# Attention of the first part: the order of scores, turns and products with v over the ten blocks, and in the drain

### What does this kernel compute?

```python
q, k, v, gate = qkv_gate(h, w_in)                     # h @ w_in, split
s = einsum(q, k) * HEAD_DIM ** -0.5 - slopes * dist   # then the band mask
m = max(max(s), sink)
p = exp(s - m)
denom = sum(p) + exp(sink - m)
o = einsum(p / denom, v)
y = (o * silu(gate)) @ w_out
```

### What was edited?

The items of the first part get tables of their own: which item has S, TR and PV behind which block. The first three items stay where they were. The last three of a group (items 3, 4, 5) stand one block later: S behind 10, 12 and 13, TR behind 12, 14 and 15, PV behind 13, 15 and 16. A new function, `spread`, writes the steps of a block in one order for all items: for the sample items the step SM used to come before OG, now OG comes first. The drain has six places instead of five, S of item 3 is in it, PLO stands behind SM and EX there, and the pieces of the output projection between the places are cut otherwise. Parts 1 to 3 are as before.

```diff
-            if drained:
-                out += gate_out + turn + low + soft + high + ex
-            elif a is not None and self.items[a]["sample"]:
-                out += turn + soft + gate_out + ex + high + low
-            else:
-                out += gate_out + turn + soft + high + ex + low
+            out += gate_out + turn + soft + high + ex + low
...
-        if p == 0:
-            places = {("q1", 1): 0, ("g0", 1): 1, ("g1", 0): 2, ("g1", 1): 3, ("kv", 1): 4, ("q0", 0): 5}
+        first_s = {5: 0, 7: 1, 8: 2, 10: 3, 12: 4, 13: 5}
+        first_tr = {7: 0, 9: 1, 10: 2, 12: 3, 14: 4, 15: 5}
+        first_pv = {8: 0, 10: 1, 11: 2, 13: 3, 15: 4, 16: 5}
...
+        def spread(a, b, c, evacs=(), before=(), split=()):
+
+            out = list(before)
+            if a is not None:
...
+                out.append(("S", a))
+            out += [("PV", c)] if c is not None else []
+            out += [("TR", b)] if b is not None else []
+            out += [e for e in evacs if e[0] == "E1"] + to_norm + [e for e in evacs if e[0] == "E2"] + list(split)
+            out += [("OG", c)] if c is not None else []
+            out += [("PH", b)] if b is not None else []
+            out += [("SM", a)] if a is not None else []
+            out += [("YH", c)] if c is not None else []
+            out += [("EX", a)] if a is not None else []
+            out += [("PLO", b)] if b is not None else []
+            out += [("YL", c)] if c is not None else []
+            to_norm[:] = [("SR", a)] if a is not None else []
+            return out
...
-        tail = [new[at] for (what, b), at in places.items() if what in ("kv", "q0")]
-        drain = [slot(a, drained=p == 0 and a != tail[0]) for a in tail + [None, None, None]]
-        plan = [(0, 0, 6), drain[0], (1, 0, 6), drain[1], (2, 0, 6), drain[2]]
         if p == 0:
-            plan += [(3, 0, 6), drain[3], (4, 0, 6), (0, 6, 7), drain[-1]]
+            i = sets[GROUPS - 1]
+            drain = [spread(i[3], i[2], i[1]), spread(i[4], None, i[2]), spread(i[5], i[3], None), spread(None, i[4], i[3]),
+                     spread(None, i[5], i[4]), spread(None, None, i[5])]
+            plan = [(0, 0, 6), drain[0], (1, 0, 6), drain[1], (2, 0, 6), drain[2], (0, 6, 7), (1, 6, 7), (2, 6, 7), drain[3],
+                    (3, 0, 7), drain[4], (4, 0, 7), drain[5]]
```

More of the change, by code:

```diff
@@ L389, in item, with slot @@
             return a
-        def slot(a, evacs=(), before=(), split=(), after=(), drained=False):
+        def slot(a, evacs=(), before=(), after=()):
             first, second = [e for e in evacs if e[0] == "E1"], [e for e in evacs if e[0] == "E2"]
@@ L400, in slot @@
             out += [("PV", c)] if c is not None else []
-            out += first + to_norm + second + list(split)
+            out += first + to_norm + second
             gate_out = [("OG", c)] if c is not None else []
@@ L418, in slot, with at_block @@
             return out
-        if p == 0:
-            places = {("q1", 1): 0, ("g0", 1): 1, ("g1", 0): 2, ("g1", 1): 3, ("kv", 1): 4, ("q0", 0): 5}
-        else:
-            places = {("q1", 0): 0, ("g0", 0): 1, ("g1", 0): 2, ("kv", 0): 3}
-        new = []
+        first_s = {5: 0, 7: 1, 8: 2, 10: 3, 12: 4, 13: 5}
+        first_tr = {7: 0, 9: 1, 10: 2, 12: 3, 14: 4, 15: 5}
+        first_pv = {8: 0, 10: 1, 11: 2, 13: 3, 15: 4, 16: 5}
+        sets = [[item(g, hp, t) for hp in range(2) for t in kinds] for g in range(GROUPS)] if p == 0 else []
+        def at_block(n, table):
+            for g in range(GROUPS):
+                if n - 10 * g in table:
+                    return sets[g][table[n - 10 * g]]
+        def spread(a, b, c, evacs=(), before=(), split=()):
+            out = list(before)
+            if a is not None:
+                if self.items[a]["tiles"][0] == 0 and (self.items[a]["g"], self.items[a]["hp"]) != (0, 0):
+                    out.append(("BI", p, self.items[a]["g"], self.items[a]["hp"]))
+                out.append(("S", a))
[11 more added lines that the diff above has]
+            return out
+        places = {("q1", 0): 0, ("g0", 0): 1, ("g1", 0): 2, ("kv", 0): 3}
+        new, block = [], 0
         s.append(("BI", p, 0, 0))
@@ L433, in attention @@
                     ("g1", ("ain", 1536 + 256 * g + P), "agate", ["E1", "E2"], dict(n=n + 4, g=g, i=1))):
-                if what == "q1":
+                if what == "q1" and p:
                     new = [item(g, hp, t) for hp in range(2) for t in kinds]
@@ L441, in attention @@
                     before = [("VT", p, g)] if (what, b) == (("q0", 0) if p else ("q1", 0)) else []
[L442 to L447, removed]
+                    if p == 0:
+                        s.extend(spread(at_block(block, first_s), at_block(block, first_tr), at_block(block, first_pv), [(e, u) for e in ks],
+                                        before, [("KS", p, g)] if (what, b) == ("q0", 0) else []))
+                        block += 1
+                        if leave:
+                            s.extend(leave.pop(0))
+                        continue
+                    after = [("KS", p, g)] if what == "kv" else []
+                    s.extend(slot(a, [(e, u) for e in ks], before, after))
                     if leave:
                         s.extend(leave.pop(0))
-        tail = [new[at] for (what, b), at in places.items() if what in ("kv", "q0")]
-        drain = [slot(a, drained=p == 0 and a != tail[0]) for a in tail + [None, None, None]]
-        plan = [(0, 0, 6), drain[0], (1, 0, 6), drain[1], (2, 0, 6), drain[2]]
         if p == 0:
-            plan += [(3, 0, 6), drain[3], (4, 0, 6), (0, 6, 7), drain[-1]]
-        else:
-            plan += [(3, 0, 4), drain[-1], (3, 4, 6), (0, 6, 7)]
-        plan += [(1, 6, 7), (2, 6, 7), (3, 6, 7)]
+            i = sets[GROUPS - 1]
[3 more added lines that the diff above has]
+                    (3, 0, 7), drain[4], (4, 0, 7), drain[5]]
+        else:
+            drain = [slot(a) for a in [new[3], None, None, None]]
+            plan = [(0, 0, 6), drain[0], (1, 0, 6), drain[1], (2, 0, 6), drain[2],
+                    (3, 0, 4), drain[-1], (3, 4, 6), (0, 6, 7), (1, 6, 7), (2, 6, 7), (3, 6, 7)]
         behind = {}
```

### What does the profiler show before the change?

One profiled execution on the slowest core, in us unless ns is written; L12 is line 12 of the kernel. 1 busy time (PEld: TensorE's weight loads), 2 busy tenths in 40 slices (PEclk: granted clock), 3 DMA queues, 4 the chain that ended last, 5 costly groups with the idle time before them and its releaser, 6 DMA issues.

```text
span 1594.3 us, 26130 instructions
## 1 busy us (share of the span) xinstructions
PE 1547.6 (97%) x9211; PEld 1317.5 (83%) x9211; DVE 882.9 (55%) x2211; ACT 728.6 (46%) x1624; POOL 428.8 (27%) x403
## 2 busy tenths in 40 slices
PE   6899999999999999999999999999999999999997
PEld 4799997888788877898888898888888888888886
DVE  3556345554555456636666534666436665366662
ACT  5344433323332333235555544666536665456653
POOL 1233521221221221112322431333313333123332
PEclk9999999999999999999999999999999999999999
DMA  9787899996999699852233465335453335643323
GB/s 347 244 291 257 304 290 334 329 365 225 325 319 382 218 316 340 324 172 87 106 108 107 136 235 188 133 133 185 159 193 129 132 130 197 205 155 134 134 80 132
DMA packets 167855, 341.96 MB, mean 214 GB/s; under 512 B 22127, under 2 KB 84927, under 8 KB 167470
## 3 DMA queue, kind: packets, MB, share of 16 engines
q1 hardware_dynamic: 158510, 308.83, 55.5%
q10 hardware_dynamic: 9216, 31.46, 5.0%
HBM read 266.13 MB, written 74.31 MB: 214 GB/s over the span
## 4 chain that ended last, share of the span: by engine, by line
PE 81%; DVE 6%; ACT 5%; issue 4%; POOL 2%; DVEq 0%; ACTq 0%; POOLq 0%
PE ps_u L1014 65%; PE ps_o L1263 4%; PE ps_s L1217 3%; PE ps_t L1236 3%; PE ps_s L1014 1%; DVE ps_u L1455 1%; ACT ps_u L1799 1%; DVE work L1600 1%; POOL acc L2000 1%; ACT work L1904 1%; DVE silu_g L1484 1%; PE ps_o L1058 1%; ACT silu_g L1819 1%; PE ps_t L1283 1%; ACT sq L1845 1%
## 5 line engine op out<-in xcount | busy, mean ns | idle before, releaser
L1014 PE MATMUL ps_u<-h_all_hi,w_hi 128*128 128x512 f32 (+2 forms) x1440 | 519.0, 360 | 7.3 <-DVE h_all_lo L1398 2.1
L1014 PE MATMUL ps_u<-h_all_hi,w_lo 128*128 128x512 f32 (+2 forms) x1440 | 511.2, 355 | 0.0
L1014 PE MATMUL ps_u<-h_all_lo,w_hi 128*128 128x512 f32 (+2 forms) x1440 | 511.0, 355 | 0.0
L1014 PEld LDWEIGHTS ps_u<-h_all_hi,w_hi 128*128 128x128 f32 x1440 | 275.0, 191 | 51.7 <-DVE silu_g L1484 6.4
L1014 PEld LDWEIGHTS ps_u<-h_all_hi,w_lo 128*128 128x128 f32 x1440 | 275.3, 191 | 36.8
L1014 PEld LDWEIGHTS ps_u<-h_all_lo,w_hi 128*128 128x128 f32 x1440 | 275.2, 191 | 35.1
L2048 POOL TENSOR_TENSOR work<-work,recip 128x512 f32<-128x512 f32 (+2 forms) x136 | 132.9, 998 | 341.9 <-DVE recip L1617 340.3
L1455 DVE TENSOR_TENSOR ps_u<-ps_u,rstd_b 128x512 f32<-128x512 f32 (+1 forms) x180 | 107.1, 596 | 204.4 <-PE ps_u L1014 204.2
L1014 PE MATMUL ps_u<-y_hi,w_hi 128*128 128x512 f32 (+1 forms) x584 | 211.1, 361 | 0.5 <-POOL y_lo L2027 0.4
L1014 PE MATMUL ps_u<-y_hi,w_lo 128*128 128x512 f32 (+1 forms) x584 | 207.5, 355 | 0.0
L1014 PE MATMUL ps_u<-y_lo,w_hi 128*128 128x512 f32 (+1 forms) x584 | 207.0, 354 | 0.0
(11 more groups left out here) (242 smaller groups left out, 2304.9 us busy)
## 6 DMA issues: line engine op xcount, KB each, us to landing
w_hi<-w_hi_kept SPq DMA_DIRECT2D x176, 512.0 KB, 4.1
w_lo<-w_lo_kept SPq DMA_DIRECT2D x176, 512.0 KB, 5.5
chunks<-in_ada_w_dram SPq DMA_DIRECT2D x32, 512.0 KB, 6.4
w_hi_kept<-w_hi ACTq DMA_DIRECT2D x28, 512.0 KB, 3.9
w_lo_kept<-w_lo ACTq DMA_DIRECT2D x28, 512.0 KB, 5.5
w_hi_kept<-fore_hi SPq DMA_DIRECT2D x24, 512.0 KB, 7.1
w_lo_kept<-fore_raw SPq DMA_DIRECT2D x24, 512.0 KB, 8.2
opening<-in_ada_w_dram SPq DMA_DIRECT2D x16, 512.0 KB, 8.9
```

The source lines that it names most:

```text
L1014: last = nc.tensor.matmul(out, w, x, start=(i == 0), stop=(i == n - 1))
```

### How long did it take before?

| | before |
|---|---|
| time, median of 3 (lowest to highest) | 1596.76 us (1596.46 to 1598.32) |
| span of the profiled execution | 1594.3 us |
| PE busy | 1547.6 us (97%) |
| DVE, ACT, POOL busy | 882.9 (55%), 728.6 (46%), 428.8 (27%) |
| stretch 700 to 800 us: PE busy, DVE busy, granted clock | 92.93, 64.25, 0.98 |
| stretch 800 to 900 us: PE busy, DVE busy, granted clock | 91.14, 65.46, 0.95 |
| stretch 1000 to 1200 us: PE busy of 200, granted clock | 199.36, 1.00 |
| chain that ended last | PE 81%, DVE 6%, ACT 5%, issue 4%, POOL 2% |
| one maximum of SM on DVE (line 1600), mean | 0.407 us, four to a full item |

### Did it help?

The kernel now needs 1.0% more time.

| | before | after |
|---|---|---|
| time, median (lowest to highest) | 1597.54 us (1596.46 to 1600.44) | 1611.72 us (1610.11 to 1617.76) |
| ratio, 95% interval | | 1.0101 (1.0083 to 1.0119) |
| span of the profiled execution | 1594.3 us | 1610.9 us |
| VT of the four groups starts at | 702.3, 750.6, 800.9, 853.3 us | 702.5, 752.1, 806.8, 861.3 us |
| first piece of the output projection behind the drain starts at | 907.5 us | 922.2 us |

The change costs 14.2 us between the medians and 16.6 us between the two traces. The starts in the table are read from the timeline of PE. Up to the first VT hardly anything differs (0.2 us); with the three passages from group to group and the drain it is 14.7 us, the output projection behind them loses 1.9 us more, the parts behind that nothing: from 954.0 us on the trace is the one of before, moved.

What follows compares the result with a forecast made beforehand. PE was taken as the busiest engine, its waits caused by the one DVE queue. The terms -6 + 12 + 0.5 gave +6.5 us, taken as 5 us: 1601.8 us, range 1590 to 1609.

Steps and rivals of the forecast that it cites:

- 6 us gained at the product with v of item 1: Before PV of item 1, PE's wait behind item 3's maxima on DVE should go: 4 groups x 1.5 = 6 us gained.
- 12 us lost in the passages: In three passages from group to group, new waits for DVE cost roughly 4 us more each: 12 us lost.
- 0.5 us in the drain: Drain about even: one place more, but less work covers the last y, about 0.5 us lost.
- new waits where maxima, the split of k and the low halves meet on DVE: Behind block 12, KS, item 4's maxima and item 3's low half follow on DVE: about 1.5 us of waiting.
- a passage from group to group costs about 4 us more: New lags at blocks 10 and 12 to 15 sum to roughly 4 us more per passage, three passages.
- 1.5 forecast: Behind block 12, after KS, item 4's maxima and item 3's low half, PE waits about 1.5 us.
- 1 forecast, from the gating on DVE alone: Behind block 13, OG stands ahead of the sample's maxima, for which VT waits: about 1 us.
- 0.8 forecast: At blocks 10 and 15, sample items' low halves stand behind full maxima: up to 0.8 us each.
- 2 forecast: Behind block 14, PH and item 4's low half follow the work on v; the wait before its PV stays about 2 us.
- the summed lags were pessimistic: For the whole sum: lags were added pessimistically, so +6.5 us was taken as 5 us, to 1601.8 us.
- the faster side: DVE catches up faster; item 1's wait, half of item 4's and some lower-clock time go: 1588 us; faster had chance 0.27.

### Why was the prediction right in its direction and wrong in its size?

The main cause of the 14.2 us: PE stands idle 12.7 us longer in the attention of the first part (29.6 us for 16.9 in the traces), because chains of short DVE and ACT steps that PE must meet became longer or start later. More than half of the loss is made in the three passages from group to group, the rest in the drain. With the last group and the drain put back alone, the kernel took 1607.88 us for 1611.72, still 10.7 us above the kernel before; the traces put 9.2 of their 16.6 us ahead of the drain.

The forecast's sum was 6 us gained at the product with v of item 1 (the second pair of tiles), 12 us lost in the passages and 0.5 us in the drain. The idle time in the traces answers to it term by term. In the three passages the forecast comes to 7.5 us, its 12 us less 4.5 us for item 1, and PE's waits there rose by 8.1 us. In the last group and the drain the forecast gained 1 us, and the waits rose by 5.1 us (elsewhere they fell by 0.5 us). That is where the sum failed; the lower clock added 3 us to PE's work in this trace.

- That the change makes the kernel slower, by new waits where maxima, the split of k and the low halves meet on DVE: right, though ACT is in these chains beside DVE. With the last group and the drain put back, the sample's maxima ahead of the gating again and the split of k one block earlier, the kernel took 1603.36 us: the two last of these steps took 7.6 us off the idle time and 4.5 us off the time.
- That a passage from group to group costs about 4 us more, the gain at item 1 not counted: right. With that gain counted, the waits of a passage rose from 3.9 to 7.4 us where no stretch at the lower clock hid one, and by 2.7 us in the trace of the changed kernel, where one did. Single waits were off: 1.4 us behind the split of k (1.5 forecast), 1.85 us before the turn of v (1 forecast, from the gating on DVE alone; the trace has the exponentials of item 4 on ACT in that chain too), 0.7 us for each sample item (0.8 forecast), and 0.9 us before the product with v of item 4 (2 forecast), which is luck: a stretch at the lower clock hid 1.6 us of it in each passage, and without one, in the kernel with the last group and the drain put back, it was 2.46 us.
- That the wait before the product with v of item 1 goes in all four groups, 6 us gained: wrong, and the first step that failed. In groups 0 to 2 it fell from 1.28, 1.46 and 1.58 us to 0.71, 1.02 and 0.98 us, and in the last group, where it had been only 0.33 us, it rose to 1.76 us: 0.2 us gained in all. The forecast took the maxima of item 3 out of the way of this item's low half, but the same change puts the gating of item 0 (1.6 us on DVE) ahead of the sample's maxima one block earlier, and the sample's exponentials and denominator stand ahead of both halves of item 1. With that order alone put back, this wait fell to under 0.15, 0.27 and 0.24 us in the three groups. The forecast applied the new order at block 13 and overlooked it at block 8.
- That the drain is about even, 0.5 us lost: wrong, the largest mis-sized term. In the traces it lost 5.5 us beyond the scores moved into it. One wait of 3.41 us, for the low half of item 3, is new, and the last wait, for the last y, is 1.3 us longer; putting the last group and the old drain back gave 3.8 us. The order of the low half isn't it: with the low half first in the drain that wait halved, another of 1.07 us appeared, and the time fell by 0.5 us.
- That the summed lags were pessimistic, so that 6.5 us were cut to 5: wrong way. Nothing caught up.
- The clock was named only for the faster side. Over the timed executions it cost the changed kernel 1.3 us more than the kernel before, which is within the spread of its four executions. In two variants the difference is clear of their spread: 5.5 us more with the sample's maxima ahead of the gating and the split of k a block earlier, and 5.6 us more with the sample's order alone in the old layout. That last kernel took 1604.47 us, 7.3 us more than before, of which idle time explains 3.5 us.

The Trainium skill, "TensorE: Matmul & The Clock Gate", section "Architectural detail: the array is 16× 32×32, not 1× 128×128", says that ScalarE and VectorE work strictly in the order of their queues. The runs here agree: with the sample's maxima put ahead of the gating a wait of 1.85 us went, and with the turn of v put behind the low half of item 4 a wait of 2.7 us moved to the scores of the next group, each time with the work unchanged.

What stays open: which part of the new drain makes its loss, and why the clock takes more in some layouts. With the sample's maxima first and the split of k a block earlier the kernel is still 7 us above the kernel before, 3.7 us of that idle time, and with the turn of v moved as well 5.0 us above it (1601.39 us). The new places as such were better in no run, but no run had them without the split of v in the way of both the product with v of item 4 and the next scores.

### What carries over to other kernels?

Lay work out by the engine that makes PE wait, not by PE's blocks: here the items were spread over PE's blocks, while DVE and ACT got the split of k, a full item's maxima and a low half behind one block. For each new place list, in order and on every engine, what stands ahead of the step that PE waits for, and follow it back to the last point where PE itself waited for, or just met, the same chain. Work taken off ahead of that point moves PE and the chain together and leaves the later wait as it is: with the split of k a block earlier one wait of 0.94 us went, and the wait of 1.85 us before the turn of v stayed. A change of order is a change at every block that has those steps: here it was priced at one block and paid at two. And when one wait of a row of chained waits goes, don't expect all of it in the time: 2.7 us of idle time removed with the split of k gave nothing that could be seen, 7.6 us removed with this and the sample's maxima put first gave 4.5 us.

### What did the runs show of the hardware?

The time at the lower of PE's two clocks (1.2 and 2.4 GHz) isn't a fixed tax. A stretch of it costs nothing when it falls in front of a wait whose end another engine sets: in the kernel after TR took 1.74 us for 1.04 and the block behind it 4.26 us for 3.3, and the wait behind them was 0.90 us for 2.46. It costs in full when it comes behind the wait, as in the kernel with the last group and the drain put back, where the matmuls of the product with v behind the gap of 2.46 us took 0.41 us for 0.28. Over all executions it took 14.0 us in the kernel before and 19.6 and 19.5 us in two kernels whose idle time was only 3.5 and 3.7 us longer, but whose longest gap in every passage was 2.9 and 2.7 us for 1.96. The longest gap alone doesn't put the kernels in order: one with gaps of 3.0 us lost 17.7 us. The Trainium skill, "TensorE: Matmul & The Clock Gate", section "What's actually happening", has the clock set by how busy PE has lately been, at half or full rate. The traces agree in part. In the kernel before, the four low stretches of this stage (granted clock 0.50) began 0.4 to 2.1 us behind the ends of gaps of 1.28 to 1.94 us; but two gaps of 1.96 us, ending at 753.4 and 856.1 us, were followed by none, and in five of the other kernels a low stretch began between 957 and 965 us with no gap over 0.15 us in the 40 us ahead of it. How much falls at the lower clock also differs between executions of one kernel: the kernel before had mean clocks of 0.986 to 0.995.
